# First attention logits ahead of the third state scan, and the first transposes of h in the third chunk

**Profile.** One profiled execution on the slowest core, in us unless ns is written; L12 is line 12 of the kernel. 1 busy time (PEld: TensorE's weight loads), 2 busy tenths in 40 slices (PEclk: granted clock), 3 DMA queues, 4 the chain that ended last, 5 costly groups with the idle time before them and its releaser, 6 DMA issues.

```text
span 1117.5 us, 17726 instructions
## 1 busy us (share of the span) xinstructions
PE 1105.8 (99%) x5979; PEld 917.9 (82%) x5979; DVE 752.0 (67%) x1073; ACT 561.1 (50%) x805; POOL 391.1 (35%) x560
## 2 busy tenths in 40 slices
PE   9999999999999999999999999999999999999997
PEld 7788888997788888888888888889877888888886
DVE  6657755789977865675575555467898787565544
ACT  6545433674873554543344544336748645453540
POOL 4889975107700188998500000011275000000001
PEclk9999999999999999999999999999999999999999
DMA  9776753644565577565367575536535666657541
GB/s 287 242 228 208 247 176 113 211 136 137 157 223 192 166 224 242 184 221 187 112 201 227 159 245 192 192 91 226 164 112 160 209 199 210 211 172 241 189 150 38
DMA packets 158655, 208.95 MB, mean 187 GB/s; under 512 B 12760, under 2 KB 107128, under 8 KB 158592
## 3 DMA queue, kind: packets, MB, share of 16 engines
q1 hardware_dynamic: 155232, 202.29, 56.7%
q10 hardware_dynamic: 2592, 3.67, 1.2%
q0 software_dynamic: 768, 2.17, 0.6%
HBM read 207.02 MB, written 1.06 MB: 186 GB/s over the span
## 4 chain that ended last, share of the span: by engine, by line
PE 82%; DVE 8%; ACT 3%; issue 3%; DMA 2%; SPq 1%; POOLq 0%; POOL 0%; DVEq 0%; ACTq 0%
PE ps L744 25%; PE ps L746 25%; PE ps L745 25%; DVE wlo L1246 4%; PE ps L768 2%; DMA raw<-in_ffn_w_up 1%; DVE score L1441 1%; ACT whi L430 1%; DMA raw<-in_w_in 1%; PE ps L758 1%; PE ps L986 1%; DVE gates L1413 1%; PE ps L1123 1%; PE ps L1125 1%; PE ps L1126 1%
## 5 line engine op out<-in xcount | busy, mean ns | idle before, releaser
L1246 DVE TENSOR_TENSOR wlo<-raw,whi 128x1024 fp32r<-128x1024 f32 (+1 forms) x371 | 475.7, 1298 | 188.4 <-ACT whi L430 174.2
L430 ACT CAST whi<-raw 128x1024 fp32r<-128x1024 f32 (+1 forms) x371 | 384.7, 1044 | 287.1 <-PE ps L746 225.2
L744 PE MATMUL ps<-whi,xh 128*128 128x512 f32 x976 | 384.4, 394 | 0.2 <-DVE wlo L1246 0.2
L746 PE MATMUL ps<-whi,xl 128*128 128x512 f32 x976 | 377.8, 387 | 0.0
L745 PE MATMUL ps<-wlo,xh 128*128 128x512 f32 x976 | 377.4, 387 | 0.0
L744 PEld LDWEIGHTS ps<-whi,xh 128*128 128x128 f32 x976 | 183.3, 188 | 39.0 <-issue 3.4
L746 PEld LDWEIGHTS ps<-whi,xl 128*128 128x128 f32 x976 | 183.2, 188 | 37.8
L745 PEld LDWEIGHTS ps<-wlo,xh 128*128 128x128 f32 x976 | 183.5, 188 | 34.9
L1671 POOL TENSOR_TENSOR rstd<-var_eps,cst 128x1 f32<-128x1 f32 x12 | 18.2, 1518 | 529.8 <-DVE var_eps L1295 520.7
L744 PE MATMUL ps<-whi,hh 128*128 128x512 f32 (+1 forms) x355 | 139.5, 393 | 0.0
L746 PE MATMUL ps<-whi,hl 128*128 128x512 f32 (+1 forms) x355 | 137.7, 388 | 0.0
(11 more groups left out here) (195 smaller groups left out, 1209.3 us busy)
## 6 DMA issues: line engine op xcount, KB each, us to landing
raw<-in_ffn_w_up SPq DMA_DIRECT2D x351, 256.0 KB, 4.0
raw<-in_ffn_w_down SPq DMA_DIRECT2D x176, 256.0 KB, 3.1
raw<-in_w_in SPq DMA_DIRECT2D x128, 256.0 KB, 3.4
raw<-in_w_branch SPq DMA_DIRECT2D x32, 256.0 KB, 3.3
raw<-in_w_out SPq DMA_DIRECT2D x32, 256.0 KB, 3.8
bias_g<-bias_rows ACTq DMA_DIRECT2D x16, 192.0 KB, 3.7
raw<-in_w_in SPq DMA_DIRECT2D x16, 148.0 KB, 2.3
affine<-in_ln_g SPq DMA_DIRECT2D x4, 512.0 KB, 5.6
```

The lines of the kernel that those rows point to most:

```text
L430: nc.scalar.copy(whi[:, s % RING, 0:w], raw[:, s % RAW, 0:w]).then_inc(S["hi_done"], 1)
L744: nc.tensor.matmul(o, ah, bh, start=start, stop=False)
L746: return nc.tensor.matmul(o, al, bh, start=False, stop=stop)
L1246: nc.vector.tensor_tensor(wlo[:, s % RING, 0:w], raw[:, s % RAW, 0:w], f32(whi[:, s % RING, 0:w]), ALU.subtract).then_inc(S["split_done"], 1)
```

**Starting point.**

| | before |
|---|---|
| time, median of 3 runs | 1118.62 us (1118.34 to 1119.22) |
| span of the profiled execution | 1117.5 us |
| TensorE busy | 1105.8 us (99%) |
| VectorE busy | 752.0 us (67%) |
| ScalarE busy | 561.1 us (50%) |
| GpSimd busy | 391.1 us (35%) |
| chain that ended last, by engine | PE 82%, DVE 8%, ACT 3%, issue 3%, DMA 2% |

**Task.**

```python
def swiglu_ffn(x, w_up, w_down):
    gate, up = jnp.split(x @ w_up, 2, axis=-1)
    return (jax.nn.silu(gate) * up) @ w_down
...
def hybrid_mixer(x, w_in, lam_re, lam_im, log_dt, b_re, b_im, c_re, c_im, d_skip, w_glu,
                 w_branch, w_out, rel_bias):
...
    y_ssm = ssm_branch(u, lam_re, lam_im, log_dt, b_re, b_im, c_re, c_im, d_skip, w_glu)
    y_attn = dsa_branch(heads(q), heads(k), heads(v),
                        qi.reshape(bsz, seq_len, IDX_HEADS, IDX_DIM), ki, wi, rel_bias)
    merged = jax.nn.sigmoid(g_ssm) * (y_ssm @ w_branch[0]) \
        + jax.nn.sigmoid(g_attn) * (y_attn @ w_branch[1])
    return merged @ w_out
...
    for l in range(DEPTH):
        x = layer_norm(ALPHA * x + 0.5 * swiglu_ffn(x, ffn1_w_up[l], ffn1_w_down[l]), ln1_g[l], ln1_b[l])
        mix = hybrid_mixer(x, w_in[l], ssm_lam_re[l], ssm_lam_im[l], ssm_log_dt[l], ssm_b_re[l],
                           ssm_b_im[l], ssm_c_re[l], ssm_c_im[l], ssm_d[l], ssm_w_glu[l],
                           w_branch[l], w_out[l], rel_bias)
        x = layer_norm(ALPHA * x + mix, ln2_g[l], ln2_b[l])
        x = layer_norm(ALPHA * x + 0.5 * swiglu_ffn(x, ffn2_w_up[l], ffn2_w_down[l]), ln3_g[l], ln3_b[l])
```

**Change tried.** In the mixer, VectorE's third scan (quarter 2) stood at step j = 2, ahead of the first pair's logits. It now stands behind them, and the first pair's reciprocal is issued between the scan's two halves (real and imaginary part). The three splits around it now follow together. In the opening of the program, TensorE's transposes of the first chunk's h stood behind the second chunk; they now stand in the third chunk, after two of the four tiles of its first pass.

```diff
--- before.py
+++ after.py
@@ -790,9 +790,9 @@
                 if t == 0:
                     ins.then_inc(S["up_done"], 1)
 
-            def up_chunk(i, f, s, c, b):
+            def up_chunk(i, f, s, c, b, between=None):
                 for t in range(NT):
-                    up_pass(i, f, s, c, b, t)
+                    up_pass(i, f, s, c, b, t, True, between if t == 0 else None)
 
             def opening():
 
@@ -840,7 +840,6 @@
                 pe.wait_ge(S["ident_landed"], 16)
                 up_pass(0, 0, 4, 1, 1, 0, False)
                 up_pass(0, 0, 4, 1, 1, 1, False)
-                h_transpose(0, 0, 0, False)
 
             def first_chunks(f, s, stage):
 
@@ -936,7 +935,8 @@
                 else:
                     first_chunks(f, s0, stage)
                 for c in range(2, PEEL):
-                    up_chunk(0, f, s0 + 4 * c, c, c % 2)
+                    first_turn = (lambda: h_transpose(0, 0, 0, False)) if f == 0 and c == 2 else None
+                    up_chunk(0, f, s0 + 4 * c, c, c % 2, first_turn)
                     h_transpose(f, c - 1, (c - 1) % 2, False)
                 with pe.Fori(0, LOOP_I) as i:
                     for e in range(2):
@@ -1404,7 +1404,7 @@
                 nc.vector.tensor_tensor(g[:, 0], g[:, 0], t[:, 0], ALU.add)
                 link(nc.vector.tensor_tensor(g[:, 1], g[:, 1], t[:, 1], ALU.subtract))
 
-            def ssm_scan(l, q):
+            def ssm_scan(l, q, between=None):
 
                 dve.wait_ge(S["decay_ready"], NQ * l + q + 1)
                 g = turned_in(q)
@@ -1412,6 +1412,8 @@
                     flat = g[:, v].rearrange("p r n -> p (r n)")
                     ins = nc.vector.tensor_tensor_scan(out=flat, data0=decay[:, q % 2].rearrange("p r n -> p (r n)"),
                                                        data1=flat, initial=0.0, op0=ALU.mult, op1=ALU.add)
+                    if v == 0 and between is not None:
+                        between()
                 ins.then_inc(S["scan_done"], 1)
 
             def idx_add(l, n):
@@ -1501,14 +1503,11 @@
                     p, rest = divmod(j - SCORES_AT, 4)
                     if j == 0:
                         ssm_turn(l, 2)
-                    if j == 2:
-                        ssm_scan(l, 2)
                     if rest == 0 and 0 <= p < N_PAIRS:
                         att_logits(l, p)
                     if j == 3:
-                        splits(s + 20, 1)
-                        invert(l, 0)
-                        splits(s + 21, 2)
+                        ssm_scan(l, 2, lambda: invert(l, 0))
+                        splits(s + 20, 3)
                     if j == 7:
                         splits(s + 23, 1)
                         invert(l, 1)
```

**Predicted.** TensorE was taken to bound the kernel, busy for 99% of the span. Third scores' delays less the opening's gain, 0.6 + 1.4 - 0.65 = +1.35 us on 1118.62 us; predicted 1119.9 us, range 1117.2 to 1121.7.

**Effect.** New time over old: 1.0028, so close to no change.

The changed kernel takes 1122.29 us (median of 8 runs, 1121.21 to 1123.43) against 1119.24 us for the kernel before in its 8 runs beside it: ratio 1.0028, 95% interval 1.0019 to 1.0037, so 3.1 us slower. A difference in us that stands beside a ratio is that of the ratio. The profiled execution has a span of 1121.6 us, 4.1 us above the span of before. (One run of before took 1223.12 us; it does not enter the ratio.)

What follows compares the result with a forecast made beforehand.

Steps and rivals of the forecast that it cites:

- TensorE bounds the kernel, so only its waits count: Whole kernel: TensorE is busy for 99% of the span, so a change counts only through TensorE waits removed or added.
- The wait at the second pair's scores goes, as the mask copies come more than 1 us earlier: Mixer, both layers: TensorE's wait for ScalarE's mask copies, 1.2 us together, 1.0 us of it in one layer, goes.
- VectorE idles for the first scores, and the second logits come 1.1 and 1.9 us later: Mixer: VectorE idles about 0.7 us (first layer) and 1.55 us (second); the inverse waits an estimated 0.3 us more.
- Beyond a slack of 0.53 us, the third scores start 0.6 and 1.4 us later than before: Third pair's scores on TensorE: masks come later than their 0.53 us slack, assumed in both layers; costs 0.6 + 1.4 us.
- GpSimd's rotation, 2.4 us later, may collide differently with the splits and add some tenths: Mixer: GpSimd's rotation, started about 2.4 us later, may collide differently with VectorE's splits; some tenths of a us, outside the sum.
- The opening gains 0.65 us: Program's opening: transposes of h, moved half a pass later, no longer wait for VectorE's h (0.7 us): about -0.65 us.

**Why the prediction was right or wrong.**

The forecast was 1119.9 us, 1.3 us above before and within 0.2% of it, with a range up to 1121.7 us. Measured were 1122.29 us, 3.1 us or 0.28% slower. The side was right, the size was not.

**The main cause.** GpSimd's rotation of the third quarter (it turns the scanned states back) starts when VectorE's scan is done. With the scan behind the first logits it starts 3.1 us later (283.56 instead of 280.42 us), is still running when VectorE turns the fourth quarter, and the two hold each other up. Two instructions of that turn take 2.17 and 1.57 us instead of 1.23 and 0.69 us, the third pair's logits come 6.2 instead of 4.1 us after that pair's scores, ScalarE's exponentials and mask copies come late with them, and TensorE waits 1.6 us at the fourth pair's scores in each layer, where before it didn't wait: 3.2 us. It is shown by leaving half of that rotation out: the changed kernel went from a ratio to before of 1.0028 to 0.9995, and the two waits at the fourth scores were gone, though VectorE still stood idle for 1.9 us ahead of the first logits and the third scores still waited 0.87 us. The same edit to the kernel before gave a ratio of 0.9995 (0.9986 to 1.0004), by the medians 1.3 us less, and left the 9.62 us between its third and fourth scores as they were.

Point by point:

- *TensorE bounds the kernel, so only its waits count.* Right: it is busy for 1106.4 us after and 1105.8 before, and its waits for mask copies rose from 1.2 to 5.0 us.
- *The wait at the second pair's scores goes, as the mask copies come more than 1 us earlier.* The wait went in both layers (in the first, those scores start at 285.02 with none). Counted from the first scores, the mask copies start 1.4 us earlier in the first layer and only 0.5 us in the second, which was enough for the 0.2 us there.
- *VectorE idles for the first scores, and the second logits come 1.1 and 1.9 us later.* Right in size when measured against TensorE: from the start of the first scores to these logits, 9.50 us became 10.49 us in the first layer and 8.67 us became 10.49 us in the second, so 1.0 and 1.8 us. The idle time itself was 2.0 us in both layers, longer than the 0.7 and 1.55 us read off the trace of before. The first scores now started 0.88 us after the end of VectorE's turn in the first layer (278.50 against 277.62), and 0.17 us ahead of it in the trace of before; why they stand otherwise stays open. And the first logits began 0.2 us after the end of the scores (279.61 against 279.43), which the reading left out.
- *Beyond a slack of 0.53 us, the third scores start 0.6 and 1.4 us later than before.* Too dear. The waits there are 0.86 and 0.85 us; less the 1.2 us that were won at the second scores, it is +0.5 us instead of +2.0. From the second logits to the end of the mask copies 5.07 us pass instead of 5.72, as the split in between began just ahead of a GpSimd operation this time (290.13 against 290.18 us) and not just behind one (288.44 against 288.27 us): 1.22 us instead of 2.19. The collision gave 0.65 us per layer here before it took more later.
- *GpSimd's rotation, 2.4 us later, may collide differently with the splits and add some tenths.* This is the step that failed. That a collision would change was said, but it was looked for at the splits and put at some tenths, and the path was followed only to the third scores. The three splits ahead of the second logits take 5.66 us, against 1.40 + 4.21 us before; the collision that cost time was with the turn of the fourth quarter, at 1.6 us per layer at the fourth scores, 3.2 us in all, the largest term of the change. The trace of before held the sign of it: a rotation of 11.3 us that ended 0.73 us into the next turn, and that was to start some microseconds later.
- *The opening gains 0.65 us.* Right in direction, on the low side: with that part alone the kernel took 1117.83 us, a ratio of 0.9989 (0.9981 to 0.9998), -1.2 us. The wait that it takes away is 0.7 us in one trace and 1.3 us in another, so one trace was too little to size it.

The forecast of +1.35 us thus had two errors that partly cancel: 1.5 us too much at the third scores, and nearly all of the 3.2 us at the fourth left out.

The sum on the waits of the two traces: +3.8 us for the mask copies, -0.7 us for h in the opening, -0.7 us for the probabilities copied at the end of the attention (L1059, a term that the prediction doesn't have), -0.5 us in two short waits for weight parts (L801, L744), and +1.4 us where TensorE waits for GpSimd's b_bar at 141 us; with 0.6 us more of busy time that is 3.9 us, against 4.1 us between the two spans. The measured times stand only 3.1 us apart. The profiled execution of the changed kernel was its slowest of eight, and the wait for b_bar differs by trace, from 0 to 1.4 us, once 0.7 us with the opening unchanged; how much of the opening's gain it takes on average stays open. The two parts alone measured +3.9 and -1.2 us, together +2.7, which agrees with 3.1 us within the intervals.

Two rivals fell. If the idle time were all, the loss should have stayed when half of the rotation was left out, as VectorE still idled for 1.9 us; it was gone. Making the first scores 2.7 us sooner, which was to win about 4 us, won 0.7 us, and the wait of 1.6 us at the fourth scores stayed; but that edit brought VectorE only about 1 us forward, so alone it would prove little. If the second half of the scan, which waits for the first pair's reciprocal, were the cause, putting the reciprocal behind the whole scan should have won 2 us; it changed nothing (1.0028 in both). The idle time is not innocent, though: together with the logits ahead of the scan it is what makes scan and rotation late, and the 0.86 us waits at the third scores come from it. Not run was the reverse proof, the kernel before with nothing but its rotation put off.

**What to carry to other kernels.**

When an operation is put off on an engine, price what it releases on the other engines as carefully as what waits behind it: here the engine that was released 3 us late stood in the way of a later operation, and that cost more than all waits on the path that was looked at. Look in the trace for the end of the released work and for the next operation of the engine that it collides with; where they already touch (here by 0.73 us), a shift is not free. And a wait won at one step is soon lost again if the steps behind it are fed by an engine that is now later: the 1.2 us won at the second scores came back as 1.7 us at the third.

**What the runs showed of the hardware.**

In these traces, VectorE and GpSimd operations that each read two tensors in SBUF exclude each other. The Trainium skill states the contention in "SBUF — State Buffer", section "Who interferes with whom": "A DVE instruction with two SBUF inputs contends with a GpSimd instruction that reads SBUF". The trace agrees: a GpSimd operation of 128x512 elements takes 1.18 to 1.30 us alone and 2.0 to 2.3 us when held up, VectorE's 128x1024 product 1.23 us alone and 2.17 us. Where both engines have such operations one after another, they alternate: each ends about one lone duration after the other engine's end (1.08, 1.06 and 0.55 us in the rows shown, the same in the second layer). VectorE's logits, which read one operand from PSUM, kept their 0.28 and 0.41 us in the middle of the rotation (288.99 us).

Not expected was how much of this depends on the phase: the same two streams, shifted by 3 us, cost one split 1.0 us less (0.7 us in the second layer) and the turn 1.4 us more (5.82 us from its first row's start to its last row's end instead of 4.40).
